# KV and ZV blocks of layer 1 in plain float32, and the rounded weights' room used as weight slots

**Profiler page.** How to read it: one execution, slowest core, us unless ns; L and a number is a source line. 1 busy time by engine, 2 the same in 40 slices (tenths; PEclk the granted TensorE clock), 3 DMA queues, 4 the chain that set the end, 5 groups by cost and what they waited for, 6 DMA issues and landing times.

```text
span 696.2 us, 13844 instructions; the slowest of 8 cores (676.0 to 696.2 us)
## 1 busy us (share of the span) xinstructions
PE 628.3 (90%) x5840; PEld 596.7 (86%) x5840; DVE 411.1 (59%) x907; ACT 230.1 (33%) x481; POOL 14.8 (2%) x30
## 2 busy tenths in 40 slices
PE   0429999999999999969999989996999999899896
PEld 0229999988899999969999989996998899888895
DVE  2688656578867734588888959986534511242212
ACT  1446021123423000357666645445322320122211
POOL 0000010012000000000000000000000100000000
PEclk9959888999999988878999998888999999989998
DMA  8999997797899998717676799999869999999980
GB/s 232 341 348 304 333 269 272 247 302 221 249 305 335 343 311 285 248 63 254 231 248 238 238 298 341 342 317 345 280 210 314 346 341 341 340 309 335 342 306 16
DMA packets 36093, 197.33 MB, mean 283 GB/s; under 512 B 5056, under 2 KB 5440, under 8 KB 19520
## 3 DMA queue, kind: packets, MB, share of 16 engines
q1 hardware_dynamic: 35600, 195.89, 84.8%
q10 hardware_dynamic: 432, 0.56, 0.3%
HBM read 196.18 MB, written 0.26 MB: 282 GB/s over the span
## 4 chain that ended last, share of the span: by engine, by line
PE 87%; SPq 3%; DVE 3%; DMA 3%; issue 2%; ACT 1%; ACTq 0%; DVEq 0%
PE PS L666 39%; PE PS L646 17%; PE PS L647 7%; PE PS L684 6%; SPq L521 3%; PE PS L750 3%; PE PS L751 3%; PE PS L752 3%; DMA WS<-weights 3%; PE PS L592 3%; PE PS L763 2%; PE PS L619 2%; PE PS L603 1%; DVE WL L993 1%; PE PS L737 1%
## 5 line engine op out<-in xcount | busy, mean ns | idle before, releaser
L666 PEld LDWEIGHTS PS<-HF,WS 128*64 128x64 f32 (+1 forms) x2004 | 164.1, 163 | 17.5 <-issue 13.0
L666 PE MATMUL PS<-HF,WS 128*64 128x66 f32 (+2 forms) x2004 | 174.3, 266 | 4.8 <-DVE HF L1061 2.4
L646 PE MATMUL PS<-H,WH 128*128 128x392 f32 x352 | 110.3, 383 | 4.4 <-DVE H L1069 4.4
L993 DVE TENSOR_TENSOR WL<-WS,WH 128x2048 fp32r<-128x2048 f32 (+1 forms) x44 | 98.1, 2235 | 3.2 <-ACT WH L808 3.1
L1005 DVE CUSTOM_DVE_ANT_0 ADA<-ADA,COND 128x1024 f32<-128x1024 f32 x80 | 95.0, 1218 | 8.5 <-DMA ADA<-ada 8.5
L808 ACT ACTIVATE WH<-WS 128x2048 fp32r<-128x2048 f32 (+1 forms) x44 | 81.9, 1871 | 45.9 <-DMA WS<-weights 45.9
L647 PE MATMUL PS<-H,WL 128*128 128x196 f32 x352 | 92.2, 262 | 0.0
L646 PEld LDWEIGHTS PS<-H,WH 128*128 128x128 f32 x352 | 71.1, 202 | 4.6 <-issue 4.6
L647 PEld LDWEIGHTS PS<-H,WL 128*128 128x128 f32 x352 | 72.8, 207 | 0.0
L646 PE MATMUL PS<-FF,WH 128*128 128x388 f32 x176 | 57.3, 395 | 2.5 <-issue 2.5
L901 ACT ACTIVATE SM<-SM,NMX 128x257 f32<-128x257 f32 (+2 forms) x48 | 22.4, 468 | 90.6 <-DVE NMX L1275 90.6
(11 more groups left out here) (131 smaller groups left out, 826.3 us busy)
## 6 DMA issues: line engine op xcount, KB each, us to landing
WS<-weights SPq DMA_DIRECT2D x126, 1024.0 KB, 11.9
ADA<-ada SPq DMA_DIRECT2D x96, 512.0 KB, 10.3
WS<-weights SPq DMA_DIRECT2D x8, 768.0 KB, 16.4
LN<-ln SPq DMA_DIRECT2D x2, 1024.0 KB, 16.3
X<-x SPq DMA_DIRECT2D x1, 1296.0 KB, 18.7
MIXW<-mixw SPq DMA_DIRECT2D x2, 512.0 KB, 12.5
MIXB<-mixb SPq DMA_DIRECT2D x1, 784.0 KB, 10.7
CST<-consts SPq DMA_DIRECT2D x1, 768.0 KB, 27.9
```

The lines of the kernel that those rows point to most:

```text
L646: mm(dst, WH[:, w, k, wc], x2, start=done + k == 0, stop=False)
L666: ins = mm(PS[p0:p0 + width, 2 * u.slot + j, 0:n], WS[w_slot[b]][:, k, c:c + width], src[:, done + k, c0:c0 + n], start=done + k == 0, sto ...
L993: v.tensor_tensor(WL[w_slot[b]][:, 0:kt], WS[w_slot[b]][:, 0:kt], WH[:, piece(b), 0:kt], ALU.subtract).then_inc(w_lo, 1)
```

**Starting point.**

| what | value |
|---|---|
| time, median of 3 runs | 707.17 us (703.66 to 711.82) |
| span of the profiled execution, slowest core | 696.2 us |
| spans of the 8 cores | 676.0 to 696.2 us |
| TensorE busy | 628.3 us, 90% |
| TensorE weight load busy | 596.7 us, 86% |
| VectorE busy | 411.1 us, 59% |
| ScalarE busy | 230.1 us, 33% |
| read from memory | 196.18 MB, 282 GB/s over the span |
| chain that ended last | TensorE 87%, VectorE 3%, DMA 3%, issue 2% |

**Computes.**

```python
h = rms_norm(x, norm1_w[l]) * (1 + sc1) + sh1
proj = h @ w_in[l]
q, k, v, z, gates = jnp.split(proj, [Q_END, K_END, V_END, Z_END], axis=-1)
y_attn = sliding_window_attention(rope(q), rope(k), v, attn_sinks[l])      # window 128
y_sgu = spatial_gating(gelu(z), ...)      # u, v = split(z); layer norm of v over the width; causal mix in chunks of 128
gate_a, gate_b = jnp.split(jax.nn.sigmoid(gates), 2, axis=-1)
x = x + g1 * ((gate_a * (y_sgu @ proj_a[l]) + gate_b * (y_attn @ proj_b[l])) @ w_out[l])
h2 = rms_norm(x, norm2_w[l]) * (1 + sc2) + sh2
x = x + g2 * conv_ffn(h2, ...)            # silu(causal conv(h2 @ w_gate)) * (h2 @ w_up), then @ w_down
```

**Patch.** In layer 1 nothing is halved any more. KV is multiplied by the general routine for plain blocks, always in 128-column pieces of the weights; ZV gets a branch of its own, one float32 matmul where there were three. H is now of layer 0 alone. HF of layer 1 holds all 194 positions instead of 66, and YS and YA of layer 1 lie in H's room. What is left of H's room holds two weight slots where it held one, and the room of WH is free for weights after the last D block of layer 0, where it was free after the last ZV block of layer 1. ScalarE writes one copy of each normalised tile where it wrote two, and VectorE forms no low half.

```diff
-HALVED = (("KV", "ZV", "G", "UP", "D"), ("KV", "ZV"))
+HALVED = (("KV", "ZV", "G", "UP", "D"), ())
...
-    H = [place(f"H{l}", [P, DT, 2, NI[l]], F32R, h_at) for l in range(DEPTH)]
+    H = place("H", [P, DT, 2, NI[0]], F32R, h_at)
     mixers = o[0]
+    HFM = [0, MAIN0[1] - IN0[1]]
+    y_bytes = 4 * DT * NM[1]
     HF, YS, YA, GA, GB, LN, MIXB, FF, VT, M = ([] for _ in range(10))
     for l in range(DEPTH):
         o[0] = mixers
-        HF.append(at(f"HF{l}", [P, DT, NM[l]], F32))
+        HF.append(at(f"HF{l}", [P, DT, HFM[l] + NM[l]], F32))
         after_h = o[0]
-        YS.append(at(f"YS{l}", [P, DT, NM[l]], F32))
         if l == 0:
+            YS.append(at(f"YS{l}", [P, DT, NM[l]], F32))
             LN.append(place(f"LN{l}", [P, 2, SGU], F32, o[0]))
-        YA.append(at(f"YA{l}", [P, DT, NM[l]], F32))
+            YA.append(at(f"YA{l}", [P, DT, NM[l]], F32))
+        else:
+            YS.append(place(f"YS{l}", [P, DT, NM[l]], F32, h_at))
+            YA.append(place(f"YA{l}", [P, DT, NM[l]], F32, h_at + y_bytes))
...
-    for offset, end, after in ((h_at + 4 * DT * 2 * NI[1], h_at + 4 * DT * 2 * NI[0], first_b[(0, "UP", FT // 2 - 1)]),
+    for offset, end, after in ((h_at + 2 * y_bytes, h_at + 4 * DT * 2 * NI[0], first_b[(0, "UP", FT // 2 - 1)]),
...
-                        width = P if k >= kt - WIDE[u.l][u.kind == "G"] else HD
+                        width = P if u.kind == "KV" or k >= kt - WIDE[u.l][u.kind == "G"] else HD
...
+                elif u.kind == "KV" and not halved(l, "KV"):
+                    plain(u, HF[l], 0, NI[l], lambda k: pe.wait_ge(h_plain, DT * l + k + 1), before)
...
+                elif u.kind == "ZV" and not halved(l, "ZV"):
+                    b = u.blocks[0]
+                    wait_loaded(pe, b)
+                    for kb, rows in enumerate(KEY_ROWS[l]):
+                        dst = PS[0:rows, 2 * s + kb // 2, (kb % 2) * BC:(kb % 2 + 1) * BC]
+                        for k in range(DT):
+                            ins = mm(dst, HF[l][:, k, kb * P:kb * P + rows], WS[w_slot[b]][:, k, :], start=k == 0, stop=k == DT - 1)
+                        if kb == 0:
+                            middle(u, before)
+                    ins.then_inc(w_done, 1)
...
-                            A(H[l][:, k, 0, c0 - IN0[l]:], NT[:, k % 4, 0:m], ACT.Identity, bias=shift).then_inc(h_hi, 1)
-                            A(HF[l][:, k], NT[:, k % 4, MAIN0[l] - c0:m], ACT.Identity, bias=shift).then_inc(h_plain, 1)
+                            if halved(l, "KV"):
+                                A(H[:, k, 0, c0 - IN0[l]:], NT[:, k % 4, 0:m], ACT.Identity, bias=shift).then_inc(h_hi, 1)
+                            A(HF[l][:, k], NT[:, k % 4, m - HFM[l] - NM[l]:m], ACT.Identity, bias=shift).then_inc(h_plain, 1)
...
-                    dve.wait_ge(h_ready, DT * nn + k - 3)
+                    if nn != 2:
+                        dve.wait_ge(h_ready, ready(nn) + k - 3)
...
-                    if k >= 0 and (not second or halved(l, "G")):
+                    if k >= 0 and halved(l, "G" if second else "KV"):
                         low(k)
```

More of the change, by code:

```diff
@@ L509, in norm_start, with ready @@
             return OUT0[-1] if nn == 2 * DEPTH else IN0[nn // 2] if nn % 2 == 0 else MAIN0[nn // 2]
+        def ready(nn):
+            return DT * (nn if nn < 2 else nn - 1)
         def norm_aux(nn):
@@ L726, in _ @@
                     for k in range(DT):
-                        pe.wait_ge(h_ready, 2 * DT * l + k + 1)
+                        pe.wait_ge(h_ready, k + 1)
                         for j in range(2):
@@ L730, in _ @@
                             dst = PS[:, 2 * s + j, 0:n]
-                            mm(dst, WH[:, w, k, wc], H[l][:, k, 0, :], start=k == 0, stop=False)
-                            mm(dst, WH[:, w, k, wc], H[l][:, k, 1, :], start=False, stop=False)
+                            mm(dst, WH[:, w, k, wc], H[:, k, 0, :], start=k == 0, stop=False)
+                            mm(dst, WH[:, w, k, wc], H[:, k, 1, :], start=False, stop=False)
                     wait_lo(pe, b)
@@ L736, in _ @@
                         for j in range(2):
-                            ins = mm(PS[:, 2 * s + j, 0:n], WL[w_slot[b]][:, k, j * P:(j + 1) * P], H[l][:, k, 0, :],
+                            ins = mm(PS[:, 2 * s + j, 0:n], WL[w_slot[b]][:, k, j * P:(j + 1) * P], H[:, k, 0, :],
                                      start=False, stop=k == DT - 1)
@@ L748, in _ @@
                         for k in range(DT):
-                            xh, xl = H[l][:, k, 0, c0:c0 + rows], H[l][:, k, 1, c0:c0 + rows]
+                            xh, xl = H[:, k, 0, c0:c0 + rows], H[:, k, 1, c0:c0 + rows]
                             mm(dst, xh, WH[:, w, k, :], start=k == 0, stop=False)
@@ L769, in _ @@
                         pe.wait_ge(h_plain, DT * (l + 1))
-                    plain(u, HF[l], 0, NM[l], never, before)
+                    plain(u, HF[l], HFM[l], NM[l], never, before)
                 elif u.kind == "PA":
@@ L779, in _ @@
                 elif turned(u) and u.kind == "UP":
-                    by_rows(u, HF[l], OUT0[l] - MAIN0[l], never, before)
+                    by_rows(u, HF[l], HFM[l] + OUT0[l] - MAIN0[l], never, before)
                 elif turned(u):
@@ L784, in _ @@
                     c0 = MAIN0[l] if u.kind == "G" or halved(l, "UP") else OUT0[l]
-                    multiply, src, c0 = (projection, H[l], c0 - IN0[l]) if halved(l, "G") else (plain, HF[l], c0 - MAIN0[l])
-                    multiply(u, src, c0, src.shape[-1] - c0, lambda k: pe.wait_ge(h_ready, 2 * DT * l + DT + k + 1)
+                    multiply, src, c0 = (projection, H, c0 - IN0[l]) if halved(l, "G") else (plain, HF[l], c0 - MAIN0[l] + HFM[l])
+                    multiply(u, src, c0, src.shape[-1] - c0, lambda k: pe.wait_ge(h_ready, ready(2 * l + 1) + k + 1)
                              if u.kind == "G" and i == 0 else None, before)
@@ L849, in consume @@
                             shift = mod_cols(l, SH1)[:, k:k + 1]
-                            A(H[l][:, k, 0, c0 - IN0[l]:], NT[:, k % 4, 0:m], ACT.Identity, bias=shift).then_inc(h_hi, 1)
-                            A(HF[l][:, k], NT[:, k % 4, MAIN0[l] - c0:m], ACT.Identity, bias=shift).then_inc(h_plain, 1)
+                            if halved(l, "KV"):
+                                A(H[:, k, 0, c0 - IN0[l]:], NT[:, k % 4, 0:m], ACT.Identity, bias=shift).then_inc(h_hi, 1)
+                            A(HF[l][:, k], NT[:, k % 4, m - HFM[l] - NM[l]:m], ACT.Identity, bias=shift).then_inc(h_plain, 1)
                         else:
-                            A(H[l][:, k, 0, c0 - IN0[l]:], NT[:, k % 4, 0:m], ACT.Copy).then_inc(h_hi, 1)
+                            A(H[:, k, 0, c0 - IN0[l]:], NT[:, k % 4, 0:m], ACT.Copy).then_inc(h_hi, 1)
                 elif u.kind == "ZV":
@@ L1060, in shift_valid @@
                     whole = halved(l, "G")
-                    v.scalar_tensor_tensor(nt if whole else HF[l][:, k], nt, shift[:, k:k + 1],
+                    v.scalar_tensor_tensor(nt if whole else HF[l][:, k, HFM[l]:], nt, shift[:, k:k + 1],
                                            CST[:, C_VALID + c0:C_VALID + COLS_X],
@@ L1068, in low @@
                     if second:
-                        ins = v.tensor_tensor(H[l][:, k, 1, c0 - IN0[l]:], nt, H[l][:, k, 0, c0 - IN0[l]:], ALU.subtract)
+                        ins = v.tensor_tensor(H[:, k, 1, c0 - IN0[l]:], nt, H[:, k, 0, c0 - IN0[l]:], ALU.subtract)
                     else:
-                        ins = v.scalar_tensor_tensor(H[l][:, k, 1, c0 - IN0[l]:], nt, shift[:, k:k + 1], H[l][:, k, 0, c0 - IN0[l]:],
+                        ins = v.scalar_tensor_tensor(H[:, k, 1, c0 - IN0[l]:], nt, shift[:, k:k + 1], H[:, k, 0, c0 - IN0[l]:],
                                                      ALU.add, ALU.subtract)
```

**Predicted.** The prediction took TensorE to bound layer 1's KV and ZV. ZV's 5.5 us more, less some 0.9 us given back by KV, made 4.6 us more: 711.8 us, between 704 and 717.

**Outcome.** The kernel now needs 1.5% more time.

The changed kernel took 716.45 us (median of 4 runs, 711.59 to 719.84) against 706.55 us for the kernel before (median of 4, with one more run beside the three of the table). The ratio is 1.0147, with a 95% interval of 1.0109 to 1.0186: the change makes the kernel slower by about 10 us. The profiled execution took 716.95 us.

What follows compares the result with a forecast made beforehand.

Steps and rivals of the forecast that it cites:

- the sum: Layer 1's KV and ZV together: ZV's 5.5 us more and KV's 0.9 us given back make 4.6 us more.
- ZV, forecast +5.5 us: Layer 1's four ZV blocks: 64 plain float32 matmuls at about 0.46 us take 29.4 us, 5.5 more than now.
- KV, the block just before ZV, forecast -0.9 us: Layer 1's KV: 16 plain matmuls take 7.3 us for 7.6, starting 0.6 us sooner; some 0.9 us given back.
- Halving passes removed: Layer 1: ScalarE's and VectorE's halving passes for five blocks go, but lay mostly behind matmuls; no gain in the sum.
- The freed room lets weights arrive earlier: Layer 1's ZV, transfers at 0.68: weights could come earlier, but later stalls lie inside blocks, so nothing is credited.
- The way to the other side: Last stage, bound by transfers: 7.4 us of transfer moved ahead comes off its end, for 704.4 us; faster by over 1%: 0.08.

**Why the prediction was right in its direction and too small in its sum.**

The forecast was 711.8 us (704 to 717), 4.6 us more than before, with 0.70 on no change beyond 1%. Measured were 716.45 us with a ratio of 1.0147: slower by over 1%, to which the forecast had given 0.22. The time lies inside the range, 0.6 us from its upper end; the loss of 9.9 us was more than twice the sum, so it was the width of the range that held it and not the working.

**The main cause.** The change made the kernel slower because the plain float32 multiplies of layer 1's four ZV blocks cost more than the three rounded products that they replace. ZV took 31.9 us for 24.3 us in the mean of the eight cores, 7.6 of the 13.7 us by which their mean span grew (the median time grew by 9.9 us). With ZV put back to rounded products, and KV left plain, the cores at full clock took 662.0 us where the kernel before took 663.8 us. At one clock, 0.83, ZV was 33.2 us plain and 25.6 us rounded. The second cause is a stall in layer 0's D stage (the last multiplies of that layer), 2.3 us where the change was first measured, and 3.9 us at full clock, next to 5.0 us for ZV. There the small loads of modulation weights land too late; loading these tiles one block earlier cut the ratio from 1.0143 to 1.0063.

**ZV, forecast +5.5 us: right in mechanism, too small on the chip first measured.** The price was scaled from layer 0's plain matmuls of 196 columns to 256, and put at 0.46 us a matmul for a clock of 0.93. The clock granted in ZV was 0.87 in the mean of the cores, and a matmul took 0.50 us (31.93 / 64). At full clock it took 0.437 us (27.94 / 64), against 0.120 us for a rounded product (22.96 / 192): 3.65 times the time for a third of the matmuls, so +5.0 us. The way of pricing was sound: scaled by the clock, 0.437 us is about 0.47 us at 0.93, an estimate, where I had 0.46. The clock was not the one that I carried over from the rounded products, and it matters more for the plain ones. From full clock to 0.83 they went from 27.9 to 33.2 us, and the rounded ones from 23.0 to 25.6 us, so the same change cost 5.0 us at the one and 7.6 us at the other.

**KV, the block just before ZV, forecast -0.9 us: about right.** Its first matmul came 0.4 us sooner after the norm's sum (3.69 for 4.09 us) and KV itself took 7.57 for 7.78 us. That is 0.6 us, and 0.7 us at full clock.

**Halving passes removed, credited with nothing: right.** ScalarE and VectorE lost five blocks of rounding, and the stages in which they did it didn't become shorter: with the multiplies plain and the slots as before, layer 0's D took 56.9 us for 56.6.

**"The freed room lets weights arrive earlier ... so I credit nothing": this step failed.** I looked for what earlier weights could give, and not for what they push back. Weights and modulation tiles share one queue. With 16 slots for 15 a weight block is asked for one block sooner, and the modulation tiles of layer 0's D stage keep their time, so each has one more megabyte ahead of it: 18.1 us to landing for 14.8 us. VectorE waits for the tiles (4.7 us in all), so the low halves of the weights that it forms come late, and TensorE idled 6.0 us in D for 2.2 us, on the slowest core of a trace at full clock. The forecast held no term for it. At full clock it is 3.9 of the 4.8 us that the sum lacks (9.4 us of mean span for 4.6); on the chip first measured it is 2.3 us, beside the 2.1 us that ZV was put too low, of 5.3 us that the sum lacks there (9.9 for 4.6).

**The way to the other side, transfers moved ahead that shorten the end, did not come.** The transfers did move: they filled 0.95 of ZV's time on the slowest core, for 0.68. But from the end of ZV to the end of the kernel the mean core took 185.3 us for 183.5 us. With the slots as they were and the arithmetic plain, layer 1's G, UP and D took 82.2 us on cores at full clock; with 16 slots they took 80.9 us, and with the early tiles as well 80.0 us, from one trace each. So the slots may give 1 to 2 us back there against the plain kernel with 15 slots; against the kernel before (79.5 us) nothing is left of it. Why plain arithmetic with 15 slots is longer in that stage is open.

**What to carry to other kernels.**

Price a change of number format per product, at the number of columns it streams and at a clock of the stretch with the new work in it: here one float32 matmul of 256 columns cost 3.65 rounded ones at full clock, so three rounded products were the cheaper. When slots are added to a ring, look at what else goes through the same queue in order: small loads that aren't moved along with the ring land later by the block that now stands ahead of them, and the engine that waits for them may hold up another. Where the clock is not the same from core to core, compare stage by stage on cores that show the same clock, before a difference is put down to the change.

**What the runs showed of the hardware that was not expected.**

The granted clock took the value 0.81 for long stretches, between full clock (2.4 GHz) and the half (1.2 GHz), and not on all cores at once. In the run with plain arithmetic and the slots as before, cores 2 and 3 ran layer 1's U to O at 0.81 while the other six ran at 1.00, and needed 110.7 us for what took the others 95 us. Core 4 and core 2 of that run, the same stage:

```profile
487.40:582.70 95.30, 93.63 (x1606) 84.84 (x1606) 32.73 (x136) 21.61 (x83) 2.77 (x6) 1.00 0.98 327
```

```profile
491.00:601.70 110.70, 109.68 (x1607) 99.36 (x1606) 32.74 (x136) 22.33 (x83) 2.69 (x6) 0.81 0.93 303
```

In the run with ZV put back, all eight cores ran this stage at 0.81. The kernel before had mean spans near 664 us at a clock of 0.966, and of 687 us on the chip first measured, at 0.92. The Trainium skill, page "TensorE: Matmul & The Clock Gate", section "Seeing it yourself", describes a peak-current limiter that takes a whole die to 13/16 of the clock once three of its cores run dense matmuls. The value agrees (0.81). But in these traces two cores of a die were held at it while the other two ran at 1.00, and in the traces of the chip on which both kernels were run last, all eight ran layer 0's U to O, 186 us of nearly unbroken matmuls, at 1.00; there the measurement decides.

TensorE's short stops inside layer 1's G, UP and D, such as one of 1.35 us at 652.96 us in the trace of before, came with loads on the queue that the page calls "instruction", one 16 KB piece about every 7 us. On core 5 of the changed kernel a piece started at 622.3 us and landed at 623.2 us, and TensorE stood still from 623.3 us for 1.36 us. Over all cores of the eight traces there are 274 stops of more than 0.25 us in this stage, and after every one of them TensorE went on 0.8 to 1.6 us after a piece had landed. More than half of the pieces came without such a stop. That TensorE waits for its instructions there fits these rows, but no run tried it.
